# Gated sum of four branches, transposed by accumulating products with the identity

**Trace summary.** The page is one execution under the profiler, slowest core; times in us unless marked ns, Lnnn a source line. Parts: engine busy times, 40 slices in busy tenths (PEclk is TensorE's granted clock), DMA queues, the critical chain, the costliest instruction groups (busy, mean ns, idle before and its releaser), DMA issues.

```text
span 564.4 us, 6460 instructions; the slowest of 8 cores (562.6 to 564.4 us)
## 1 busy us (share of the span) xinstructions
PE 539.9 (96%) x2466; PEld 386.1 (68%) x2466; DVE 415.6 (74%) x645; ACT 215.0 (38%) x253; POOL 90.9 (16%) x67
## 2 busy tenths in 40 slices
PE   2999999999999999989999999999999889999996
PEld 1334667768888878859878755555568657888885
DVE  3289668677979999723699889942239989889884
ACT  5657432210000020043110144434367577777762
POOL 0000043322333534000000100072080000000000
PEclk9999999999999999999999999999999999999999
DMA  7997911332535210498783599678779999999940
GB/s 223 334 334 259 263 82 75 114 110 75 182 125 215 75 45 31 125 300 268 275 279 143 165 326 349 237 264 258 266 239 299 344 343 346 340 344 333 332 163 37
DMA packets 21406, 125.78 MB, mean 223 GB/s; under 512 B 2176, under 2 KB 4352, under 8 KB 7680
## 3 DMA queue, kind: packets, MB, share of 16 engines
q1 hardware_dynamic: 19648, 120.62, 63.4%
q10 hardware_dynamic: 1728, 4.76, 2.6%
HBM read 124.85 MB, written 0.52 MB: 222 GB/s over the span
## 4 chain that ended last, share of the span: by engine, by line
PE 77%; DVE 16%; ACT 3%; DMA 2%; issue 1%; SPq 0%; DVEq 0%; ACTq 0%
PE ps L739 13%; PE ps L741 13%; PE ps L740 13%; PE ps L831 10%; PE ps L878 8%; DVE kspec L1571 4%; DVE raw_lo L1761 4%; PE ps L610 3%; PE ps L920 2%; PE ps L632 2%; PE ps L946 2%; PE ps L640 2%; DMA xr<-in_xc 2%; DVE macc L1505 1%; DVE cfo L1677 1%
## 5 line engine op out<-in xcount | busy, mean ns | idle before, releaser
L1761 DVE TENSOR_TENSOR raw_lo<-raw,raw_hi 128x2048 fp32r<-128x2048 f32 x41 | 93.6, 2290 | 9.1 <-ACT raw_hi L1110 8.0
L1110 ACT ACTIVATE raw_hi<-raw 128x2048 fp32r<-128x2048 f32 x41 | 78.5, 1915 | 15.0 <-PE ps L741 15.0
L831 PE MATMUL ps<-raw,ho 128*128 128x512 f32 x144 | 65.5, 598 | 0.0
L739 PE MATMUL ps<-h_hi,whi 128*128 128x512 f32 x128 | 52.5, 410 | 0.7 <-DVE h_lo L1430 0.5
L741 PE MATMUL ps<-h_hi,wlo 128*128 128x512 f32 x128 | 50.0, 391 | 0.0
L740 PE MATMUL ps<-h_lo,whi 128*128 128x512 f32 x128 | 49.8, 389 | 0.0
L878 PEld LDWEIGHTS ps<-ho,raw 128*128 128x128 f32 x384 | 47.0, 190 | 3.8 <-issue 3.8
L831 PEld LDWEIGHTS ps<-raw,ho 128*128 128x128 f32 x144 | 26.1, 190 | 33.1 <-issue 31.7
L878 PE MATMUL ps<-ho,raw 128*128 128x130 f32 (+1 forms) x384 | 47.4, 282 | 0.0
L739 PE MATMUL ps<-whi,h_hi 128*128 128x512 f32 x112 | 43.9, 392 | 0.3 <-ACT kraw L1110 0.3
L741 PE MATMUL ps<-whi,h_lo 128*128 128x512 f32 x112 | 43.6, 389 | 0.0
(11 more groups left out here) (256 smaller groups left out, 980.9 us busy)
## 6 DMA issues: line engine op xcount, KB each, us to landing
raw<-in_w SPq DMA_DIRECT2D x98, 1024.0 KB, 11.4
mod_w<-in_w SPq DMA_DIRECT2D x8, 1024.0 KB, 20.6
xr<-in_xc SPq DMA_DIRECT2D x8, 512.0 KB, 13.2
a_b<-in_bias ACTq DMA_DIRECT2D x8, 320.0 KB, 9.7
raw<-in_w SPq DMA_DIRECT2D x2, 512.0 KB, 12.7
xr<-in_xc SPq DMA_DIRECT2D x1, 1024.0 KB, 11.9
modr<-in_gbias ACTq DMA_DIRECT2D x1, 1024.0 KB, 13.9
w_sb<-in_w SPq DMA_DIRECT2D x1, 768.0 KB, 14.8
```

The source lines that it names most:

```text
L739: mmul(o, a_hi, b_hi, start=start, stop=False)
L831: mm = mmul(o, x[:, k0 + k, :], place[:, k * width:(k + 1) * width], start=start and k == 0, stop=stop and k == n - 1)
L1110: return nc.scalar.activation(o, i, f, **kw)
L1761: tt(raw_lo[SLOT[WHERE[kind, i]]][:, :], place[:, :], hi_place(kind, i)[:, :].bitcast(F32), ALU.subtract).then_inc(s_lod, 1)
```

**Timings so far.**

- median of the timed runs: 569.51 us
- profiled execution, its own time: 567.17 us
- span of its slowest core: 564.4 us
- spans of the eight cores: 562.6 to 564.4 us
- granted TensorE clock, by core: 0.999 to 1.0
- busy share: PE, PEld, DVE, ACT, POOL: 96%, 68%, 74%, 38%, 16%

**Task.**

```python
def mixer(proj, attn, filt, ..., w_o):
    y_a = shortconv_branch(...)          # each ends in a product with its own (512, 1024) weight
    y_na = attn @ w_na_out
    y_hy = hyena_branch(...)
    y_cf = conformer_branch(...)
    g = jax.nn.sigmoid(proj[..., OFF_G:])
    merged = (g[..., 0 * D_MODEL:1 * D_MODEL] * y_a + g[..., 1 * D_MODEL:2 * D_MODEL] * y_na
              + g[..., 2 * D_MODEL:3 * D_MODEL] * y_hy + g[..., 3 * D_MODEL:4 * D_MODEL] * y_cf)
    return merged @ w_o
...
x = x + g1 * x_mix
x = x + g2 * swiglu(modulate(rmsnorm(x, g_norm2[l]), sh2, sc2), w_ffn_in[l], w_ffn_out[l])
```

**Patch.** For the last branch (`s_yev` 7 and 8) VectorE only multiplies into `ytmp`. TensorE adds it: the sum of the first three branches is multiplied with the identity into banks 6 and 7 as soon as it is there, and the products of `ytmp` with the identity accumulate on it. Transposes become ordinary products, and there are 16 of them in place of 8. The two products of constants ahead of the transposes are gone.

```diff
@@ -1041,13 +1041,20 @@
-            keep_running(5, 2)
+            def merged_turn(half, of, last):
+
+                for k in range(4):
+                    c = 4 * half + k
+                    mm = mmul(bank(6 + half)[:, k * P:(k + 1) * P], of[:, c * P:(c + 1) * P], ident,
+                              start=k == 0 and not last, stop=k == 3 and last)
+                return mm
+
+            for half in range(2):
+                pe.wait_ge(s_yev, 5 + half)
+                merged_turn(half, mrg, False)
             for half in range(2):
                 pe.wait_ge(s_yev, 7 + half)
-                for k in range(4):
-                    c = 4 * half + k
-                    mm = turn(bank(6 + half)[:, k * P:(k + 1) * P], mrg[:, c * P:(c + 1) * P])
-                mm.then_inc(s_mtr, 1)
+                merged_turn(half, ytmp, True).then_inc(s_mtr, 1)
@@ -1775,10 +1782,12 @@
                 if n < 2:
                     tt(mrg[:, t], y, g, ALU.mult).then_inc(s_yev, 1)
                     dve.wait_ge(s_yev, n + 1)
-                else:
+                elif n < 6:
                     own.done(tt(ytmp[:, t], y, g, ALU.mult))
                     tt(mrg[:, t], mrg[:, t], ytmp[:, t], ALU.add).then_inc(s_yev, 1)
                     dve.wait_ge(s_yev, n + 1)
+                else:
+                    tt(ytmp[:, t], y, g, ALU.mult).then_inc(s_yev, 1)
```

**Forecast.** The bound was a chain of waits through VectorE, TensorE and ScalarE, not an engine's total work. Additions worth 1.4 us, offset by slower TensorE products, left a 0.6 us gain: 568.9 us, between 567.0 and 570.8.

**Outcome.** New time over old: 0.9963, so close to no change.

The changed kernel takes 565.91 us (median of 5 runs, 565.55 to 566.30). Its ratio to the kernel before is 0.9963, with a 95% interval of 0.9952 to 0.9975: 1.4 to 2.7 us faster. (The 569.51 us shown for the kernel before is the median of three runs, one of them disturbed, and over 19 undisturbed runs on one chip, timed later, its median was 567.62 us.)

A forecast was written before the change was run, and what follows sets the result against it.

The forecast's parts named there:

- the two additions lay on the path: VectorE's last two additions, 0.69 us each, delay the second w_o chunk; removing them is worth 1.4 us if turns stay cheap.
- what is gained there reaches the end: After the second w_o chunk's split, the chain's gain reaches the kernel's end; no engine there waits for a weight's transfer.
- One reading: After the change's place, the chain of waits runs through VectorE and ScalarE to about 478 us, then through TensorE.
- TensorE would then end the wait: Before ScalarE's second copy, TensorE's products fill it until 445.0 to 445.4; TensorE, no longer VectorE, ends the wait.
- The 32 instructions: TensorE's 16 products with the identity, two instructions each, take about 3.5 to 3.9 us from 441.45.
- The upper end: The 3.9 us for TensorE's 32 instructions, with 0.123 us each in the nearest such products.
- the small products would be paced by their own weight loads: In TensorE's 32 instructions, loads without overlap at 0.19 us last 6.1 us; end 1.6 us later, 571.1; slower by over 2%: 0.01.
- the clock would stay full: Around the turns the clock should stay full, TensorE being busier over these 4 us than before.
- The sum: For the whole kernel, a gain of 0.5 to 0.8 us, likeliest 0.6, about 0.1%; within 2%: 0.98.

**Why the prediction was right in its chain and short in its sum.**

**The main cause.** VectorE's last two additions stood on the path from the last branch product to the split of the second chunk of `w_o`. Left out at no price, they shorten that stretch by 1.57 us (5.76 to 4.19) and the mean span of a core by 1.56. Having TensorE add instead costs 0.8 us of that, so the change shortens the stretch by 0.75 us (5.76 to 5.01) and the mean span by 0.87 (563.86 to 562.99). The span of the slowest core fell by 0.97 us. Some 0.7 us more come from beyond the spans, that is, from the kernel's own time less the span of its slowest core (2.52 to 1.80 us). The 0.97 and the 0.7 us make the 1.7 us of the timed comparison (567.59 to 565.90).

**That the two additions lay on the path, and that what is gained there reaches the end: right.** The prediction had VectorE's last addition, the turn, ScalarE's copy and the low part as one chain, whose gain comes out in the time in full, and no weight transfer or later wait took it back. The gain of the stretch shows whole in the spans, in the changed kernel as in the one without additions. The two additions were put at 1.4 us and were worth 1.57, since two multiplications in a row also take less (1.28 us for two) than two that each have an addition behind them. One reading was incomplete: between the split of the second `w_o` chunk and ScalarE's work at 455.4 us the chain of the kernel before runs through 5.5 us of TensorE's products, and not through VectorE and ScalarE alone. It changed nothing in the sum.

**That TensorE would then end the wait: right.** The 32 instructions were put at 3.5 to 3.9 us with the last result 0.15 us later; they took 3.58 us at 0.112 us each, without a break, and the last result landed 0.16 us later (441.52 to 445.26, 3.74 us in all). The upper end came from a neighbour's mean of 0.123 us, in which a third of the instructions were 158 and not 130 columns wide. VectorE was finished 1.6 us earlier. With the two products of constants kept ahead of them, 1.72 us came on top of the stretch. After the change TensorE goes from the first `w_o` chunk to the second with 0.52 us between the starts of two products, where products in a row are 0.23 us apart (0.99 us before the change): if VectorE's split came still earlier, at most 0.3 us more could be had before TensorE's own products with the first chunk set the pace. The kernel's two instructions for one float32 product of 128 columns thus take 0.224 us. The Trainium skill (FP8 and Floating Point Precision, TensorE Precision Notes) says that a true float32 product takes four passes. With the isolated gap of 128 / 2.4 + 2.5 = 55.8 ns that the Trainium skill gives for 128 columns (TensorE: Matmul & The Clock Gate, Back-to-back issue gap), an estimate is 4 x 0.0558 = 0.223 us, and this trace agrees. With the 81 ns that the same section gives for a stream of weight loads and products, the estimate would be 0.324 us; the 0.224 us of this trace, which is such a stream, decide for the first.

**That the small products would be paced by their own weight loads (the way to a slower kernel): did not happen.** A load takes 0.19 us and is followed by the next after 0.11 (16 loads in 1.87 us); they overlap each other, and 32 of them did not take the 6.1 us of 32 loads end to end.

**That the clock would stay full: right, and more hung on it than was said.** The change removes the products of constants that held the clock there, and puts real work in their place at once. With the constants removed from the kernel before and nothing in their place, TensorE idled 2.23 us on the slowest core, the granted clock fell from 1.0 to 0.50 (1.2 GHz) until about 451 us, and the kernel became 0.28% slower. The cores of these runs whose mean clock stayed at 0.998 or above had spans of 563.48 us, no longer than before; those at 0.994 or below had 565.65 us.

**The sum, a gain of 0.6 us and a time of 568.9: too small a gain and too long a time.** Taken as a time, 565.91 us lies under the range of 567.0 to 570.8. Taken as a ratio to the 569.51 us from which the range was laid out, the range is 0.9956 to 1.0023, and the measured 0.9963 lies just inside. That it does owes more to the width left for the spread between executions than to the sum. Two terms of the sum were wrong; of the 3.0 us between 568.9 and 565.9 the gain accounts for 1.1 (1.7 and not 0.6) and the base for 1.9. First, it took the time to move only as the chain inside the span moves (0.6 forecast, 0.75 measured in the stretch), and had no term for what lies between the slowest span and the kernel's own time. That is no constant: it is 1.8 us in three kernels whose TensorE has 2486 or 2490 matrix products and 20 transfers of instructions, and 2.3 to 2.5 us on average in three with 2462 or 2466 and 19. With only the two products of constants of the kernel before cut into twelve small ones, so that the count rose from 2466 to 2486, the mean span stayed at 563.88 us and this part fell to 1.82 us. Second, the sum was taken off 569.51 us, a median of three runs; 19 later runs of the kernel before have a median of 567.62 us. The profiled execution's own time, 567.17 us, already stood in the table.

On the part beyond the spans the Trainium skill (Runtime: NRT & Kernel Launch, Instruction fetch mechanics) says that each engine's instructions are fetched in blocks of 256 ahead of execution, at a cost mostly hidden. One more transfer of instructions (20 against 19, 0.33 against 0.31 MB) shows in the three kernels with the shorter time beyond the spans. Whether a block's end is the reason, no run here shows.

**What stays open.** What happens in the time beyond the spans, and why it is shorter in three of the six kernels, was not found. Of the 0.87 us of mean span, 0.75 are in the stretch; the remaining 0.1 us is no more than the means of 5 and of 19 runs leave uncertain.

**What to carry to other kernels.**

An addition on VectorE that ends a chain can be moved into TensorE's accumulation, but price both sides at once: here 1.57 us of additions came off and 0.8 us of float32 products, two instructions for each where a transpose is one, went on, and the wait moved to TensorE. The products of constants that held the clock could go here because real products took their place in the same gap; with nothing there the kernel lost 0.28%. For effects under half a per cent, compare spans core by core and own times separately, with an unedited kernel timed as a control: part of a timed gain can lie outside everything that the chain of waits explains.

**What the runs showed of the hardware that was not expected.**

- With the two products of constants left out, TensorE idled 2.2 to 3.0 us and then ran only transposes. In the profiled execution every core went to half the clock for about 3.4 us (five cores) or 6.8 us (three), with products of 512 columns 0.43 us apart in place of 0.23; in other executions of the same kernel a few cores kept a mean clock of 0.998 or 0.999 and lost no time.
- The time between the slowest core's span and the kernel's own time was 1.76 to 1.87 us in every run of three kernels and scattered from 1.76 to 3.03 in those of the kernel before; twelve small products of constants in place of two large ones were enough to change from one to the other.
